# A two-layer encoder on eight cores: PSUM banks in turn, larger output chunks with more weights loaded early, moved products in the first attention and a split projection

### What is the reference?

```python
def rmsnorm(x, gain):
    y = x * lax.rsqrt(jnp.mean(x * x, axis=-1, keepdims=True) + EPS)
    return y * gain

def swiglu(h, w_in, w_out):
    g, u = jnp.split(h @ w_in, 2, axis=-1)
    return (jax.nn.silu(g) * u) @ w_out

for i in range(DEPTH):
    h = h + 0.5 * swiglu(rmsnorm(h, norm_gains[i, 0]), w_ffn_in[i, 0], w_ffn_out[i, 0])
    hn = rmsnorm(h, norm_gains[i, 1])
    if i % 2 == 0:      # bidirectional differential attention, 8 heads, position bias
        h = h + diff_attention(hn, ...)
    else:               # neighbourhood attention on the 8 x 64 grid, windows of 8 x 16
        h = h + neighbourhood_attention(hn, ...)
    h = h + 0.5 * swiglu(rmsnorm(h, norm_gains[i, 2]), w_ffn_in[i, 1], w_ffn_out[i, 1])
    gate = jax.nn.sigmoid(rmsnorm(h, norm_gains[i, 3]) @ w_ple_gate[i] + b_ple_gate[i])
    h = h + gate * (p[i] @ w_ple_proj[i])
```

### What was edited?

- Units of an input product take eight PSUM banks in an order of their own for each block, and a unit waits for the scaling of the unit eight before it; before, six banks were used and the wait was for the unit four before it. The wo product writes eight different banks instead of six.
- The output product of block 2 takes its 22 weight blocks as 8 + 8 + 6 for a tile instead of 6 + 6 + 5 + 5. Its ring has six triples instead of eight; the two that are left hold six more chunks of the second attention, loaded during this product.
- At the end of the first attention a quarter of the last value product is done behind the turn of the second-last head, and parts of the wo product are done between the last steps of the attention.
- The two chunks of the last projection are apart in the stream: the first product is done behind the first turn of the own-token part.

```diff
@@ -69,7 +69,8 @@
 IN2_FIRST = 6
-OUT_CUTS = (0, 6, 12, 17, 22)
+OUT_CUTS = ((0, 6, 12, 17, 22), (0, 6, 12, 17, 22), (0, 8, 16, 22))
+RING_OUT = 6
 V_PARTS = (((0, 512), (512, 256), (768, 256)), ((0, 512), (512, 512)))
@@ -98,12 +99,14 @@
         else:
-            _stage(("out", _f), [b - a for a, b in zip(OUT_CUTS, OUT_CUTS[1:])] * DT, _raw)
+            _stage(("out", _f), [b - a for a, b in zip(OUT_CUTS[_f], OUT_CUTS[_f][1:])] * DT, _raw)
         if _j == 0:
             _stage(("kqv", _l), [DT] * (3 * DT), _l == 1)
             _stage(("wo", _l), [DT] * DT, True)
+            if _l == 1:
+                _stage(("proj", 1), [DT], True)
         else:
-            _stage(("proj", _l), [DT] * 2, True)
+            _stage(("proj", 0) if _l == 0 else ("proj2", 1), [DT] * (2 - _l), True)
             _stage(("gate", _l), [DT] * DT, True)
 N_CHUNKS = len(CHUNKS)
 N_SPLIT = FIRST["kqv", 1]
@@ -153,28 +156,33 @@
 def later(n, turns):
-    return max(k for k in range(n, N_ATTN + 1) if _turn(k) <= _turn(n) + turns)
+    if n >= N_OUT2:
+        return n + RING_OUT - 1
+    return max(k for k in range(n, N_OUT2 + RING_OUT) if _turn(k) <= _turn(n) + turns)
 def _triple(n):
     if n < N_WIN:
         return n % RING
+    if n >= N_OUT2:
+        return WIN_ORDER[(_turn(N_OUT2) + (n - N_OUT2) % RING_OUT) % RING_WIN]
     return WIN_ORDER[_turn(n) % RING_WIN]
-_ring = [_triple(N_ATTN - RING_WIN + r) for r in range(RING_WIN)]
-EARLY_PLACES = [("once", i) for i in range(ONCE)] + [("spare", i) for i in range(LATE, SPARE)]
+_ring = [_triple(N_ATTN - RING_OUT + r) for r in range(RING_OUT)]
+_left = [_triple(N_OUT2 - 2 + r) for r in range(2)]
+EARLY_PLACES = ([("once", i) for i in range(ONCE)] + [("spare", i) for i in range(LATE, SPARE)]
+                + [(i, 0) for i in _left] + [(i, part) for i in _left for part in (1, 2)])
 RAW_PLACES = ([(i, 0) for i in _ring] + [(i, part) for i in _ring for part in (1, 2)]
-              + [("spare", i) for i in range(SPARE)])
+              + [("spare", i) for i in range(SPARE)] + EARLY_PLACES[ONCE + SPARE - LATE:])
 N_EARLY = N_SPLIT + len(EARLY_PLACES)
-EARLY_AT = {N_IN2 + 14 + 4 * _i: N_SPLIT + _j
-            for _i, _j in enumerate(j for j in range(len(EARLY_PLACES)) if j not in (1, 7))}
-EARLY_AT[FIRST["out", 2] + RING_WIN + 4] = N_SPLIT + 1
-EARLY_AT[FIRST["out", 2] + RING_WIN + 10] = N_SPLIT + 7
+EARLY_AT = {N_IN2 + 14 + 4 * _i: N_SPLIT + _j for _i, _j in enumerate((0, 2, 3, 4, 5, 6))}
+EARLY_AT.update({N_OUT2 + _m: N_SPLIT + _j for _m, _j in
+                 ((2, 8), (5, 9), (10, 1), (12, 10), (14, 7), (16, 11), (18, 12), (20, 13))})
 BIAS_B_AT = N_IN2 + 10
@@ -224,9 +232,12 @@
 B_G, B_U, B_OUT, B_SUM, B_SUM_ATTN, B_O_SUM = 0, 2, 4, 6, 3, 1
-T_WO, T_TURN, T_SUM, T_OUT, T_STEP, T_ACT = 0, 1, 2, 3, (4, 5), (6, 7)
-T_PROJ, T_GATE = 0, 4
-WO_BANK = (0, 2, 3, 7, 4, 6, 3, 7)
+T_WO, T_TURN, T_SUM, T_OUT, T_STEP, T_ACT = 0, 1, 7, 3, (4, 5), (6, 7)
+T_PROJ, T_GATE = 2, 4
+WO_BANK = (0, 2, 3, 7, 4, 6, 5, 1)
+IN_BANKS = ((0, 2, 1, 3, 7, 5, 4, 6), (0, 3, 2, 7, 4, 5, 1, 6), (0, 2, 1, 3, 7, 5, 4, 6))
 WO_EARLY = 3
@@ -729,11 +740,13 @@
         NU_IN = [0, 2, 4]
         IN_EARLY = [(), (0, 2, 1), (0, 2, 1)]
-        BEGIN_BANKS = {4: 7, 5: 5}
-        def in_bank(u):
-            return BEGIN_BANKS.get(u, (B_G, B_U)[u % 2] + u // 2 % 2)
+        def in_bank(f, u):
+            return IN_BANKS[f][u % 8]
+        def bank_units(f, bank):
+            return [u for u in range(2 * FT) if in_bank(f, u) == bank]
         WARM, FILL, B_WARM = 22, 4, 7
@@ -769,10 +782,10 @@
                         if k == 0:
                             weights_wait(pe, n0 + u)
-                            bank = in_bank(u)
+                            bank = in_bank(f, u)
                             if f == 2:
                                 pe.wait_ge(z_ready, 4 + bank + 1)
-                            elif bank in WO_BANK:
+                            else:
                                 pe.wait_ge(h_new, H0["wo", 0] + WO_BANK.index(bank) + 1)
...
                     weights_wait(pe, n0 + u)
-                    if u >= 6:
-                        pe.wait_ge(scaled, f * 2 * FT + u - 3)
+                    if u == 7:
+                        pe.wait_ge(inv_ready, 3 * nu + 3)
+                    if u >= 8:
+                        pe.wait_ge(scaled, f * 2 * FT + u - 7)
                     mm = products(u, 0, DT)
                 mm.then_inc(chunk_done, 1)
                 if f > 0 and u == 1:
@@ -941,13 +957,17 @@
         def ffn_out_pe(pe, f):
-            n0, mode = FIRST["out", f], MODE_IN[f]
+            n0, mode, cuts = FIRST["out", f], MODE_IN[f], OUT_CUTS[f]
+            per = len(cuts) - 1
             for m in range(DT):
-                for q in range(4):
-                    n = n0 + 4 * m + q
+                for q in range(per):
+                    n = n0 + per * m + q
                     weights_wait(pe, n)
+                    if m < 2 and q == 0:
+                        pe.wait_ge(scaled, f * 2 * FT + bank_units(f, B_OUT + m)[-1] + 1)
                     if m == 0:
-                        pe.wait_ge(act_lo_ready, f * FT + OUT_CUTS[q + 1])
+                        pe.wait_ge(act_lo_ready, f * FT + cuts[q + 1])
                     if m >= 2 and q == 0:
...
                     for b in range(CHUNKS[n][0]):
-                        k = OUT_CUTS[q] + b
+                        k = cuts[q] + b
                         mm = block(pe, mode, B_OUT + m % 2, n, b, act_of(f, k), k == 0,
...
             n0, nu, mode = FIRST["out", f], NU_IN[f] + 1, MODE_IN[f]
+            per = len(OUT_CUTS[f]) - 1
             for m in range(DT):
-                n = n0 + 4 * m
-                for q in range(4):
+                n = n0 + per * m
+                for q in range(per):
                     split_hi(act, min(ahead_of(n + q) - 2, N_GATE - 1) if f == 1 else
-                             ahead_of(n + q) - 2)
+                             ahead_of(n + q) - (0 if f == 2 else 2))
                 if mode == WIN:
-                    act.wait_ge(chunk_done, n + 4)
+                    act.wait_ge(chunk_done, n + per)
                     side_copy(act, ("out", f, m), ps[:, B_OUT + m % 2, W:W2])
...
             elif MODE_IN[f] == FULL:
-                dve.wait_ge(chunk_done, FIRST["out", f] + 4 * m + 4)
+                dve.wait_ge(chunk_done, FIRST["out", f] + (len(OUT_CUTS[f]) - 1) * (m + 1))
                 total = ps[:, bank, :]
...
             for m in range(DT):
-                split_lo(dve, n0 + 4 * m + RING_WIN - 3)
+                split_lo(dve, n0 + (len(OUT_CUTS[f]) - 1) * m + RING_WIN - 3)
                 residual_dve(dve, "out", f, m, B_OUT + m % 2, 0.5)
                 norm_dve(dve, nu, m)
@@ -1096,15 +1117,23 @@
                                start=k == 0, stop=k == DT - 1)
             return mm
-        def wo_early_pe(pe):
+        WO_FIRST, WO_BEFORE_TURN = 2, 4
+        def wo_first_pe(pe):
             x = X[0]
             pe.wait_ge(x["o_normed"], DT - 2)
             pe.wait_ge(x["v_by_dve"], 6)
+            wo_part(pe, 0, 0, WO_FIRST)
+        def wo_early_pe(pe):
+            x = X[0]
+            wo_part(pe, 0, WO_FIRST, DT - 2)
             pe.wait_ge(x["head_newton"], 2 * DT)
-            for m in range(WO_EARLY):
+            for m in range(1, WO_EARLY - 1):
                 wo_part(pe, m, 0, DT - 2)
+            wo_part(pe, WO_EARLY - 1, 0, WO_BEFORE_TURN)
         def wo_pe(pe):
...
             for m in range(WO_EARLY + 2, DT):
-                before = WO_BANK.index(WO_BANK[m])
-                if before < m:
-                    pe.wait_ge(h_new, H0["wo", 0] + before + 1)
                 wo_part(pe, m, 0, DT).then_inc(chunk_done, 1)
         def wo_act(act):
@@ -1252,10 +1280,13 @@
                                   inv_tok[:, j:j + 1], None, ALU.mult
                                   ).then_inc(X[0]["v_by_dve"], 1)
-        def values_act(act, part):
+        def values_act(act, part, tiles=(2, 3)):
             act.wait_ge(X[0]["inv_tok_ready"], 1)
-            act.wait_ge(chunk_done, v_done(0, part))
-            for j in (2, 3):
+            if part == 2 and tiles == (2,):
+                act.wait_ge(v_half_done, 2)
+            else:
+                act.wait_ge(chunk_done, v_done(0, part))
+            for j in tiles:
                 act.activation(v_a[:, j, v_cols(part)], v_sums(part, j),
...
             for k in range(4):
+                if t == DT - 2 and k == 3:
+                    pe.wait_ge(x["v_by_act"], 6)
                 mm = pe.matmul(ps[:, 5, 0:W], v_a[:, k, t * P:(t + 1) * P], at_a[:, k, :],
                                start=k == 0, stop=k == 3)
             mm.then_inc(x["pv_done"], 1)
@@ -1472,8 +1505,9 @@
             turn_inv_pe(pe, 0)
+            kq_pe(pe, 1, 0, 0, 2)
             head_sums_pe(pe, 0, 0)
-            kq_pe(pe, 1, 0)
+            kq_pe(pe, 1, 0, 2, DT)
             kq_pe(pe, 1, 1)
...
```

(76 more changed lines are left out.)

### What does the profiler show before the change?

The page is one execution under the profiler, slowest core; times in us unless marked ns, Lnnn a source line. Parts: engine busy times, 40 slices in busy tenths (PEclk is TensorE's granted clock), DMA queues, the critical chain, the costliest instruction groups (busy, mean ns, idle before and its releaser), DMA issues.

```text
span 1044.1 us, 14731 instructions; the slowest of 8 cores (1035.5 to 1044.1 us)
## 1 busy us (share of the span) xinstructions
PE 1021.6 (98%) x5682; PEld 843.9 (81%) x5682; DVE 506.4 (49%) x1027; ACT 474.9 (45%) x904; POOL 177.8 (17%) x89
## 2 busy tenths in 40 slices
PE   8999999999999999999999999999999999999996
PEld 6888888888888887888888999999999999365331
DVE  5622212222111122688847999665899865133001
ACT  5533223332233333477647766556876564134101
POOL 0544444444454334100000000000000000000000
PEclk9999999999999999999999999999999999999999
DMA  7533322322333342333436976577899679998997
GB/s 201 163 95 101 100 87 95 101 84 68 86 98 89 102 130 66 116 104 103 129 127 213 299 252 198 173 243 261 273 322 291 175 243 277 336 315 287 312 334 251
DMA packets 58901, 190.62 MB, mean 183 GB/s; under 512 B 6864, under 2 KB 7760, under 8 KB 58832
## 3 DMA queue, kind: packets, MB, share of 16 engines
q1 hardware_dynamic: 56320, 184.41, 56.4%
q10 hardware_dynamic: 2512, 5.28, 1.9%
HBM read 189.40 MB, written 0.26 MB: 182 GB/s over the span
## 4 chain that ended last, share of the span: by engine, by line
PE 89%; DMA 4%; DVE 2%; ACT 1%; issue 1%; POOL 1%; SPq 0%; ACTq 0%; DVEq 0%
PE ps L587 18%; PE ps L594 13%; PE ps L599 13%; PE ps L595 13%; PE ps L588 8%; PE ps L1880 7%; DMA w_raw<-in_w 3%; PE ps L1613 2%; PE ps L1626 2%; PE ps L1164 1%; PE ps L1006 1%; PE ps L1199 1%; PE ps L1201 1%; PE ps L1200 1%; PE ps L1368 1%; DMA gains_x<-in_x 1%
## 5 line engine op out<-in xcount | busy, mean ns | idle before, releaser
L517 ACT CAST w_hi<-w_raw 128x1024 fp32r<-128x1024 f32 (+1 forms) x242 | 223.9, 942 | 183.1 <-PE ps L599 172.6
L522 POOL TENSOR_TENSOR w_lo<-w_raw,w_hi 128x1024 fp32r<-128x1024 f32 (+2 forms) x81 | 176.3, 2185 | 249.8 <-ACT w_hi L517 249.8
L522 DVE TENSOR_TENSOR w_lo<-w_raw,w_hi 128x1024 fp32r<-128x1024 f32 (+2 forms) x161 | 171.6, 1086 | 7.7 <-ACT w_hi L517 7.5
L594 PE MATMUL ps<-x_hi,w_hi 128*128 128x512 f32 x416 | 165.3, 397 | 3.7 <-DVE x_lo L685 3.7
L595 PE MATMUL ps<-x_lo,w_hi 128*128 128x512 f32 x416 | 161.7, 389 | 0.0
L599 PE MATMUL ps<-x_hi,w_lo 128*128 128x512 f32 x416 | 161.5, 392 | 0.0
L587 PE MATMUL ps<-xw,w_hi 128*128 128x368 f32 x352 | 101.1, 363 | 2.6 <-DVE g_win L906 2.2
L587 PE MATMUL ps<-xw_g,w_hi 128*128 128x368 f32 x352 | 99.0, 358 | 0.1
L587 PE MATMUL ps<-act_w,w_hi 128*128 128x368 f32 x352 | 98.7, 358 | 0.0
L594 PEld LDWEIGHTS ps<-x_hi,w_hi 128*128 128x128 f32 x416 | 78.2, 188 | 20.6 <-ACT w_hi L542 3.0
L599 PEld LDWEIGHTS ps<-x_hi,w_lo 128*128 128x128 f32 x416 | 78.1, 188 | 18.0
(11 more groups left out here) (232 smaller groups left out, 1515.0 us busy)
## 6 DMA issues: line engine op xcount, KB each, us to landing
w_raw<-in_w SPq DMA_DIRECT2D x245, 512.0 KB, 6.0
w_raw<-in_w SPq DMA_DIRECT2D x48, 384.0 KB, 3.9
w_spare<-in_w SPq DMA_DIRECT2D x31, 512.0 KB, 17.7
w_raw<-in_w SPq DMA_DIRECT2D x48, 320.0 KB, 3.6
bias_a<-in_bias_a ACTq DMA_DIRECT2D x16, 192.0 KB, 2.7
w_once<-in_w SPq DMA_DIRECT2D x4, 512.0 KB, 7.3
gains_x<-in_x ACTq DMA_DIRECT2D x3, 512.0 KB, 13.0
w_raw<-in_w SPq DMA_DIRECT2D x4, 256.0 KB, 9.5
```

The source lines that it names most:

```text
L517: act.copy(w_buf[i][1][:, 0:size], w_buf[i][0][:, 0:size]).then_inc(hi_ready, 1)
L522: eng.tensor_tensor(w_buf[i][2][:, 0:size], w_buf[i][0][:, 0:size], w_buf[i][1][:, 0:size].bitcast(F32), ALU.subtract).then_inc(done, 1)
L594: pe.matmul(ps[:, bank, :], hi, x[0], start=first, stop=False)
```

### What were the times without the change?

| what | us |
|---|---|
| time, median of 3 runs (1043.12 to 1043.69) | 1043.46 |
| the profiled execution's own time | 1045.89 |
| its span, slowest core (core 6) | 1044.1 |
| spans of cores 0 to 7 | 1041.8, 1035.8, 1037.0, 1042.2, 1035.5, 1040.0, 1044.1, 1036.7 |
| TensorE busy in the span | 1021.6 (98%) |
| VectorE busy | 506.4 (49%) |
| ScalarE busy | 474.9 (45%) |
| bytes moved, mean rate | 190.62 MB, 183 GB/s |

### What happened to the run time?

Run time stayed within half a per cent, down by 0.23%.

| | before | changed kernel |
|---|---|---|
| time, median of 15 runs, us | 1044.22 | 1041.91 |
| profiled execution's own time, us | 1045.89 | 1040.96 |
| its span, slowest core, us | 1044.1 (core 6) | 1039.2 (core 0) |
| spans of cores 0 to 7, us | see above | 1039.2, 1035.8, 1035.2, 1039.1, 1038.4, 1033.7, 1038.0, 1033.2 |
| busy TensorE / VectorE / ScalarE, us | 1021.6 / 506.4 / 474.9 | 1019.7 / 504.0 / 474.1 |

The ratio is 0.9977, 95% interval 0.9969 to 0.9984: 2.4 us faster, where 8.1 us had been forecast. The two profiled executions lie further apart: the spans of their slowest cores differ by 4.9 us, since the one before took 1.7 us more than the median of its kernel and the one after 1.0 us less.

What follows compares the result with a forecast made beforehand. TensorE is busy 98% of the span, so only its gaps can be won: 1.8 + 2.2 + 0.8 + 2.8 + 1 = 8.6 us at most, some 0.5 us returning; 1043.5 less 8.1 is 1035.4 us, range 1031.8 to 1040.0.

Steps and rivals of the forecast that it cites:

- want of bandwidth: Tail: queues are full (share 0.99, 318 GB/s), so the 1.9 + 0.9 us of waits for weights come from bandwidth.
- The step that failed: Tail: six more early chunks (3.1 MB) loaded in an earlier stretch remove 2.8 us of waits and perhaps 1 us of broken overlap.
- The early part's price: Third output stage: some 0.5 us may return as waits, eight early chunks sharing the queue with a ring of six.
- the way to a slower kernel that the forecast named: Third output stage short of weights: 24 chunks each wait 0.5 us, 12 us added, about 1047 us; chance of slower 0.06.
- the waits for at_a: End of first attention: two waits, covered by moved value products and first parts of the wo product, 1.8 us saved.
- the one for g_win: Second block's input units: eight banks in turn, waiting on the unit eight back instead of four, remove a 2.2 us wait.
- nothing for h_w: Behind wo: eight banks remove a 1.6 us wait, but x and weight tiles come right behind, so no gain counted.
- "just" in time: Behind wo: transfers that start once wo is done must land in time, and are expected just to; no size given.
- the split projection: Tail: one projection chunk moved behind the first turn fills 0.8 us of the 1.4 us TensorE waits for x_o.

### Why was the prediction wrong?

The forecast was 1035.4 us, 8.1 us faster; measured were 2.4 us. It got the direction right. One of its steps failed outright and took 3.8 of the 8.1 us with it; two other terms had the wrong size or stood in the wrong place, and a loss of 0.6 us was not seen.

**The main cause: how much is left to load in the tail is set by the buffers, not by what was loaded before.** The tail is the last 80 us, the core's own tokens, where weights are loaded at full rate. The forecast read 0.99 DMA share and 2.8 us of waits for weights there as want of bandwidth, and concluded that 3.1 MB (six chunks) loaded earlier would take these waits away and 1 us more. That the tail wants bandwidth held: its weights land 1.60 to 1.65 us apart on every core. The step that failed is the one from "loaded earlier" to "less to load in the tail". Between block 2 and the tail lies the second attention, and there the queue fills every free buffer and then has to wait until TensorE gives one back. Both kernels fill 33 buffers again there and behind. Before the change the queue just about caught up (share 0.98 in 926 to 950 us on the slowest core); after it, it caught up earlier and then idled (share 0.55, 3.5 MB not moved in 24 us). At the start of the second attention 95 or 96 chunks are still to land before and 89 or 90 after; at the first turn of the own-token part, where the tail begins, 43 chunks are left to issue in both kernels, on all eight cores, and 46 to land. TensorE's waits for weights in the tail are 2.6 us before and 2.5 us after, in the mean of the cores.

With the early part taken out of the changed kernel the tail stays at 80.2 us and the ratio is 0.9972 (0.9961 to 0.9983) against 0.9977 with it; with the early part alone the kernel before takes 1.0006 (0.9997 to 1.0015) of its time; and with the same early chunks but six buffers less to refill, 49 chunks are left, the tail grows by 9.2 us and the kernel takes 1050.2 us. The tail's length is that of a fixed number of transfers: 46 chunks to land, about 1.6 us each, and 6.1 us behind the last of them.

**The early part's price.** It was put at 0.5 us. Cutting the output product of block 2 into larger chunks, with eight early chunks beside a ring of six, made it about 1 us longer in the mean of the cores (49.5 to 50.5 us; 50.4 with the early part alone), by waits for w_lo of 0.5 to 1.4 us on six cores of the changed kernel and for act_w of 0.4 to 0.7 us on three. Larger chunks, a smaller ring and more early chunks were not tried apart. So the way to a slower kernel that the forecast named, that this stage runs short of weights, was real, but at 1 us and not at its 12 us.

**The end of the first attention and block 1.** The forecast counted the waits for at_a at their full 1.8 us and the one for g_win at its full 2.2 us, and nothing for h_w. With the moved products alone the ratio was 0.9989 (0.9976 to 1.0002), with the banks alone 0.9986 (0.9977 to 0.9996): about 1.1 and 1.5 us. By these intervals alone neither forecast size is ruled out. The profiles, one of each kernel, say where the step went wrong, which is to take a wait that ends last at its full length on every core. (In each pair of cores, 0 and 1 to 6 and 7, one is 3 to 7 us slower than the other, and the slower ones set the time.)

For at_a: with the moved products alone, the faster core of each pair gained 1.8 us at the end of the attention, as forecast (122.3 to 120.6 us), but the slower one, which sets the time, only 0.7 us (123.3 to 122.6 us), since it next waited 0.7 to 1.3 us for o_sq.

For g_win: with the banks alone, the slower cores took 103.4 us for the input product of block 1, against 103.5 us before. Behind g_win stood w_lo and xw, and there all of the wait came back. What the banks gained on these cores lies ahead of that product, 123.3 to 122.1 us at the end of the attention, where waits of 0.3 to 1.6 us for h_w are gone. That is the term which the forecast had put at nothing. That the sum came near is in part luck: a term that was missed stood in for one that did not come.

In the changed kernel both together make the end of the first attention 2.0 us and the input of block 1 1.1 us shorter in the mean of the cores (2.3 and 1.5 us on the slower ones). Core 6 before, 554.7 to 658.7 us:

```profile
PE ps L587 <- DVE g_win L906: 2.2, 1, 2.2
PE ps L587 <- DVE w_lo L522: 0.4, 1, 0.4
```

and core 6 after, 551.1 to 653.2 us:

```profile
PE ps L598 <- DVE w_lo L533: 1.2, 2, 0.8
PE ps L598 <- DVE xw L696: 0.7, 1, 0.7
```

2.6 us of waits became 1.9 us, while the stage went from 104.0 to 102.1 us. Some 0.5 us of this is there in every kernel with the new banks, also on cores that never waited for g_win (100.15 to 99.6 us), and stands in no wait; where it comes from was not followed. The forecast had said of the weights behind wo that they would land "just" in time. On the slower cores they did not: ScalarE, which splits them, waited 2.4 us for them on core 6 before (554 to 585 us) and not at all on core 7 (551 to 582 us).

**What held.** That the split projection would be worth about 0.8 us: the second wait for x_o is gone (1.4 to 0.7 us), and in all kernels with the split the tail is 80.2 to 80.3 us, in all without it 81.3 to 81.8 us (the kernel with fewer buffers aside). That is a little more than the filled gap. A likely reason, not shown, is that its chunk gives a buffer back at once, so the first refill of the tail starts 1.7 us after the turn (959.2 to 960.9 us) instead of 2.6 us (962.5 to 965.1 us), and the tail is a row of refills. The split was not run by itself.

**What the forecast did not see.** Two key blocks moved ahead of the first head sums make the projections of the first attention 0.6 us longer in every kernel that has them: a wait of 0.5 us for inv_tok is gone, and one of 1.0 us for a w_lo of GpSimd has come. Why that one comes at its full length was not followed, and the two blocks were not moved by themselves.

Summed over the stages of the mean core: projections of the first attention + 0.6, its end - 2.0, input of block 1 - 1.1, output of block 2 + 1.0, tail - 1.0, together - 2.5 us; the ratio of the times gives 2.4 us less. That the two agree so well is in part chance: on the slower cores of these two profiles the same sum is 3.5 us. Of the 8.1 us forecast, 3.8 us were the tail's transfers, which gave nothing.

### What carries over to other kernels?

A prefetch ahead of a full queue only helps if the queue never has to wait for a buffer between the two. Count what is left to issue when the critical stretch begins: if that number is fixed by the buffers, earlier loading does not lower it. Six buffers less raised it by six here; that more buffers, or an earlier release, would lower it follows from the same count but was not run. And a wait that ends last is worth only its distance to the next one behind it, on the core that is slowest.

### What did the runs show of the hardware?

In each of the seven profiles of the table of stages, one core of each pair (0 and 1, 2 and 3, 4 and 5, 6 and 7) is 3 to 7 us slower than the other, and which of the two changes from run to run. The slow one gets fewer bytes in a stretch where both load weights. In 545 to 577 us of the kernel before, for cores 6 and 7:

```profile
545.00:577.00 32.00, 27.82 (x187) 26.78 (x186) 21.29 (x47) 20.74 (x38) 0.00 (x0) 1.00 0.73 222
...
545.00:577.00 32.00, 31.48 (x217) 30.87 (x216) 25.56 (x54) 25.45 (x48) 0.00 (x0) 1.00 0.83 271
```

222 GB/s on one, 271 GB/s on the other, and 3.7 us of TensorE's time between them; the other pairs show 232 and 268, 241 and 266, 243 and 266 GB/s. In part this is because core 6 comes to block 1 3.5 us later than core 7; but counted from each core's own start of block 1, the sixth of the chunks that are issued from there on lands after 21.2 us on core 6 and after 16.2 us on core 7. What decides which core of a pair is the slow one was not looked into. In the kernel before, the wait for g_win stood only on the four slow cores (1.5 to 2.2 us), so only they could gain by its removal, and they are the ones that set the time. The Trainium skill, page "DMA: Bandwidth & Descriptors", section "Bandwidth", says that with both cores of an HBM domain streaming each gets roughly half of the domain's bandwidth, about 358 GB/s. In the tail, where all cores load without a pause, the traces show 318 and 325 GB/s, some 10% below that; in the bursts the halves are not equal.
